# Attention denominators of four key tiles issued together behind the rope products of a score, with a ring of eight exponential pairs

### What does this kernel compute?

```python
for blk in range(seq // Q_BLOCK):
    q0, q1 = blk * Q_BLOCK, (blk + 1) * Q_BLOCK
    s = (jnp.einsum('bhqd,bhkd->bhqk', q_nope[:, :, q0:q1], k_nope[:, :, :q1])
         + jnp.einsum('bhqr,bkr->bhqk', q_rope[:, :, q0:q1], k_rope[:, :q1]))
    s = s.astype(jnp.float32) * scale
    mask = (q0 + jnp.arange(Q_BLOCK))[:, None] >= jnp.arange(q1)[None, :]
    p = jax.nn.softmax(jnp.where(mask, s, -jnp.inf), axis=-1).astype(v.dtype)
    outs.append(jnp.einsum('bhqk,bhkv->bhqv', p, v[:, :, :q1]))
```

### What does the change do?

- The denominators of four key tiles (eight products) are formed together, in the round after the fourth, behind the rope products of the score that is issued ahead and before the value product. The last four of the group's last pair come behind its last value product.
- The ring of exponentials has eight slots in place of four, and an exponential waits for the denominators of the tile eight before it.
- The spreading products go from behind key tiles 1 and 3 to behind 2 and 4 (in the first group from 1 and 2 to 2 and 3). The first logarithm moves behind exponential 3, the second behind exponential 5 (in the first group it stays behind 3), and VectorE's scaling of the output from behind mask 4 to behind mask 5 (in the first group it stays at 3).

```diff
-PT = [17, 0, 2, 36]
+PT = [17, 0, 2, 36, 28, 30, 32, 34]
...
-            if kt >= nkt - 2:
+            if kt >= nkt - 4:
                 return T.full('sum', g, p)
-            return p_used, sum(4 * (2 * i + 1) for i in range(g)) + p * (nkt // 2 - 1) + kt // 2 + 1
+            return p_used, sum(4 * i for i in range(g)) + p * g + kt // 4 + 1
...
+                def denominators(bi):
+
+                    p, k4 = bi // nkt, bi % nkt - 3
+                    if k4 == 0:
+                        claim('sum', g, p)
+                    for k in range(k4, k4 + 4):
+                        if k >= 4 * g:
+                            pe.wait_ge(p_masked, 16 * g + 4 * p + k - 4 * g + 1)
+                        for hl in range(2):
+
+                            quad, m, first = (64 * hl + 32 * (k % 2), 32, k < 2) if g else (64 * hl, 64, k == 0)
+                            qk = P * max(k - 4 * g, 0)
+                            ins = e.matmul(T[('sum', g, p)][quad:quad + m, qk:TG], ONES[:, 0:m], AR[:, PT[(p * nkt + k) % 8] + hl, qk:TG],
+                                           start=first, stop=(k >= nkt - 2 if g else k == 3))
+                    ins.then_inc(T.fills('sum', g, p) if k4 == nkt - 4 else p_used, 1)
+
                 score(*blocks[0])
                 for bi, (p, kt) in enumerate(blocks):
                     if bi + 1 < len(blocks):
                         score(*blocks[bi + 1])
+                    if bi and bi % 4 == 0:
+                        denominators(bi - 1)
...
-                    if kt == 1:
-                        claim('sum', g, p)
-                    if kt % 2 == 1:
-                        for k in (kt - 1, kt):
-                            for hl in range(2):
-
-                                quad, m, first = (64 * hl + 32 * (k % 2), 32, k < 2) if g else (64 * hl, 64, k == 0)
-                                qk = P * max(k - 4 * g, 0)
-                                ins = e.matmul(T[('sum', g, p)][quad:quad + m, qk:TG], ONES[:, 0:m], AR[:, PT[(bi - kt + k) % 4] + hl, qk:TG],
-                                               start=first, stop=(k >= nkt - 2 if g else k == 3))
-                        ins.then_inc(T.fills('sum', g, p) if kt == nkt - 1 else p_used, 1)
-                    if p > 0 and kt in (1, 2 if g == 0 else 3):
-                        spread_sums(p - 1, int(kt > 1))
+                    if p > 0 and kt in (2, 3 if g == 0 else 4):
+                        spread_sums(p - 1, int(kt > 2))
+                denominators(len(blocks) - 1)
...
-                    if bi >= 4:
-                        act.wait_ge(*p_done(g, bi - 4))
-                    pt = PT[bi % 4]
+                    if bi >= 8:
+                        act.wait_ge(*p_done(g, bi - 8))
+                    pt = PT[bi % 8]
...
-                    if p > 0 and kt in (2, 3 if g == 0 else 4):
-                        log_sum_of(g, 2 * p - 2 + int(kt > 2))
+                    if p > 0 and kt == 3:
+                        log_sum_of(g, 2 * p - 2)
+                    if p > 0 and kt == (3 if g == 0 else 5):
+                        log_sum_of(g, 2 * p - 1)
...
-                        if p > 0 and kt == (3 if g == 0 else 4):
+                        if p > 0 and kt == (3 if g == 0 else 5):
                             attention_out(g, p - 1)
```

More of the change, by code:

```diff
@@ L195, in plan_psum @@
                     T.tile(('o', g, p), 4, 2)
-                if kt == 1:
-                    T.tile(('sum', g, p), 6)
+            T.tile(('sum', g, p), 6)
             for hl in range(2):
@@ L1149, in dve_program @@
                         if r >= 0:
-                            pt, q0 = PT[(p * nkt + kt) % 4], P * r
+                            pt, q0 = PT[(p * nkt + kt) % 8], P * r
                             dve.wait_ge(*T.done('s', g, p, kt))
```

### What did one profiled run look like?

The page is one execution under the profiler, slowest core; times in us unless marked ns, Lnnn a source line. Parts: engine busy times, 40 slices in busy tenths (PEclk is TensorE's granted clock), DMA queues, the critical chain, the costliest instruction groups (busy, mean ns, idle before and its releaser), DMA issues.

```text
span 1579.4 us, 21013 instructions; the slowest of 8 cores (1570.9 to 1579.4 us)
## 1 busy us (share of the span) xinstructions
PE 1394.0 (88%) x6804; PEld 595.2 (38%) x6804; DVE 714.8 (45%) x1140; ACT 778.1 (49%) x1224; POOL 81.0 (5%) x156
## 2 busy tenths in 40 slices
PE   2969988999989987998999998799899999988995
PEld 1324433444323443444422344344442234433442
DVE  6544554442653445533444344643354233545234
ACT  2337666133466673413356668341336657756033
POOL 0000000000000000000000000000000000000000
PEclk9989999999999999999999999999999999999998
DMA  7616758897743758788572375978857117565871
GB/s 172 116 32 110 131 94 167 135 153 153 129 122 70 126 103 155 141 154 165 82 151 54 57 134 104 171 129 153 168 83 143 29 37 127 111 119 96 151 135 54
DMA packets 38283, 186.25 MB, mean 118 GB/s; under 512 B 4753, under 2 KB 4881, under 8 KB 21282
## 3 DMA queue, kind: packets, MB, share of 16 engines
q0 software_dynamic: 21888, 152.18, 57.3%
q1 hardware_dynamic: 15954, 32.42, 6.8%
q10 hardware_dynamic: 336, 0.30, 0.1%
HBM read 321.60 MB, written 15.47 MB: 213 GB/s over the span
## 4 chain that ended last, share of the span: by engine, by line
PE 73%; ACT 10%; DVE 9%; issue 6%; DMA 1%; DVEq 0%; ACTq 0%; POOLq 0%
PE psb L390 49%; PE psb L551 4%; PE psb L598 3%; PE psb L520 3%; PE psb L400 2%; PE psb L523 2%; ACT Sbf L790 1%; ACT AR L874 1%; PE psb L562 1%; DVE Sst L1018 1%; PE psb L532 1%; DVE xin L970 1%; ACT R L833 1%; DMA ws<-wstream 1%; PE psb L449 1%
## 5 line engine op out<-in xcount | busy, mean ns | idle before, releaser
L390 PE MATMUL psb<-Rb,ws 128*128 128x512 bf16 x2176 | 501.3, 384 | 23.3 <-ACT TMP L736 10.2
L390 PE MATMUL psb<-AR,ws 128*128 128x512 bf16 x2048 | 465.4, 382 | 29.5 <-DVE R L1232 10.2
L390 PEld LDWEIGHTS psb<-Rb,ws 128*128 128x128 bf16 x2176 | 210.5, 99 | 290.5 <-issue 59.5
L390 PEld LDWEIGHTS psb<-AR,ws 128*128 128x128 bf16 x2048 | 199.1, 98 | 284.0 <-issue 54.4
L874 ACT ACTIVATE AR<-psb 128x1024 bf16<-128x1024 f32 (+3 forms) x160 | 141.8, 895 | 95.7 <-PE psb L523 94.7
L901 ACT ACTIVATE TMP<-psb 128x512 f32<-128x512 f32 x128 | 73.6, 595 | 222.0 <-PE psb L390 218.2
L1249 POOL DMA_DIRECT2D ws<-wstream x152 | 80.8, 532 | 1446.7 <-PE psb L390 1292.9
L1218 DVE TENSOR_TENSOR AR<-TMP 128x512 bf16<-128x512 f32 x128 | 86.0, 689 | 112.9 <-ACT TMP L901 112.6
L819 ACT ACTIVATE AR<-R 128x512 bf16<-128x512 f32 x64 | 40.4, 631 | 159.2 <-DVE R L1232 80.4
L551 PE MATMUL psb<-AR,V 128*128 128x512 bf16 (+3 forms) x320 | 87.8, 357 | 31.9 <-DVE AR L1152 13.3
L520 PE MATMUL psb<-AR,KT 128*128 128x512 bf16 (+3 forms) x320 | 87.8, 357 | 3.3 <-DVE TMP L1140 3.2
(11 more groups left out here) (142 smaller groups left out, 1406.1 us busy)
## 6 DMA issues: line engine op xcount, KB each, us to landing
ws<-wstream POOLq DMA_DIRECT2D x132, 1024.0 KB, 9.7
AR<-x SPq DMA_DIRECT2D x16, 512.0 KB, 13.0
out<-TMP SPq DMA_DIRECT2D x32, 256.0 KB, 4.0
ws<-wstream POOLq DMA_DIRECT2D x8, 768.0 KB, 8.4
R<-h_spill SPq DMA_DIRECT2D x24, 256.0 KB, 4.9
ws<-wstream POOLq DMA_DIRECT2D x8, 512.0 KB, 5.1
ws<-wstream POOLq DMA_DIRECT2D x4, 800.0 KB, 9.4
h_spill<-TMP SPq DMA_DIRECT2D x12, 256.0 KB, 7.4
```

Source lines behind the costliest of these rows:

```text
L390: ins = e.matmul(T[key][0:m, :], wv[:, kc, col0:col0 + m], rhs[kc], start=(kc == 0), stop=(kc == n - 1))
```

### How fast was the old version?

| quantity | before |
|---|---|
| time, median of 3 runs | 1582.93 us (1579.62 to 1583.10) |
| the profiled execution's own time | 1581.24 us |
| its span, slowest core | 1579.4 us |
| TensorE products busy | 1394.0 us, 88% |
| ScalarE busy | 778.1 us, 49% |
| VectorE busy | 714.8 us, 45% |
| granted TensorE clock, by core | 0.970 to 0.974 |
| L562 denominators, 320 products | 128*32 128x512 x216: 23.9 us busy |
| L874 exponentials, 160 | 141.8 us busy, 895 ns each |
| L551 value products, idle before them | 31.9 us |

### What was expected?

TensorE was taken to bound the attention stage, with ScalarE's exponentials only just hidden. Full groups -6.5 us, diagonal groups -3 us and give-back +4 us made -5.5 us, so about 1577.4 us, range 1571 to 1584.

### Faster or slower?

Run time went down by 0.75%.

The changed kernel takes 0.9925 of the time before (95% interval 0.9906 to 0.9943): a median of 1569.45 us beside 1583.01 us of the kernel before in the same job. On 1583 us the ratio is -11.9 us (-9.0 to -14.9). The forecast was -5.5 us.

The account below looks back on a forecast made before the run.

Parts of the forecast that it names:

- TensorE sets the pace: Attention stage: TensorE bounds it, ScalarE's exponentials are only just hidden, and two last-group rounds have no idle row between them.
- a fixed price beside its work: Four denominators behind a value product: 0.41 us, about 0.22 us work and 0.19 us going into and out of narrow form.
- the full groups of four: 24 full groups of four key tiles: 0.32 us saved, 0.05 us taken back, 0.27 us each, 6.5 us together.
- the 16 diagonal ones: 16 diagonal groups of four: about 0.2 us each, 3 us, as a pair's last denominators move into the output-bank wait.
- the give-back: First query group: later spreading product delays two pair boundaries and the stage end by 1.3 us each, costing about 4 us.
- The rival: Every score waits on ScalarE's exponential, later logarithms delay second-group masks, full groups save nothing: about 1586 us; slower given 0.09.

Follow-up runs that it names:

- The place alone: Kernel before with its blocks of four denominator products, for two key tiles, issued behind the next score's rope products, ring of four kept: 0.9929, 1570.01 us beside 1580.79 us.
- the grouping alone: Kernel before with blocks of eight denominator products behind every fourth key tile's value product, and a ring of eight: 0.9939, 1570.83 us beside 1580.79 us.

### Why was the prediction right in its direction and too small by half?

**The main cause.** The kernel is faster because the denominator products of attention take less of TensorE's time: they stand in fewer blocks, and each stands between a score and a value product, where TensorE would partly be waiting anyway, for VectorE at the end of every head pair and for ScalarE or VectorE while they are busy with the logarithms and the scaling. With the later spreading products taken out of the change, place and grouping together brought the kernel to 0.9873 (0.9850 to 0.9896) of the time before, and the attention stages fell by 22.2 us. The place alone brought 0.9929 and 13.2 us, the grouping alone 0.9939 and 12.3 us; in stage time they overlap by 3.3 us, which the timed runs don't resolve. The ring of eight alone brought nothing that can be told from noise (0.9987, 0.9972 to 1.0003). The third part of the change, later spreading products, logarithms and scaling, gives back 9.1 us of stage time (0.0052 by the timed ratios, some 8 us), which leaves the 13.1 us seen between the two traces and the 11.9 us of the timed runs.

**Right: TensorE sets the pace, and a block of narrow products has a fixed price beside its work.** The forecast read 0.41 us for a block of four behind a value product, of which 0.19 us was taken as going in and out, and 0.5 us for a block of eight behind rope products. Measured are 0.41 and 0.63 us for four and eight products behind a value product, and 0.33 and 0.55 us behind rope products. So four products are 0.22 us of work, and the fixed part is 0.19 us behind a value product and 0.11 us behind rope products: there one change of form was already being paid. The Trainium skill, TensorEngine Tiling (Array Packing), Key Properties, says that a change of tiling mode drains TensorE; the trace agrees in that each such change has a price: 0.11 us for the one that a block adds behind rope products, and 0.08 us more for the second one that it adds behind value products.

**Slightly off: the full groups of four.** The forecast took 0.27 us each, 6.5 us in 24 groups. Four rounds fell from 6.10 to 5.75 us, 0.35 us, some 8.4 us. The forecast took 0.05 us of each group back, because the rounds without a block would leave the exponential uncovered; that had the wrong sign. A late exponential shows as 0.37 us instead of 0.32 us from rope product to value product. It comes once in four rounds now and came twice before.

**The step that failed first: "the 16 diagonal ones bring about 0.2 us each, 3 us".** This was the gain that the forecast gave to the groups of key tiles on the diagonal. Without the later spreading products the stages fell by 22.2 us; what is not in the full groups is some 13.8 us, and the forecast had 3 us for it. Two pieces of it can be read from the rows. In the first query group, which has only diagonal tiles, the blocks are 64 columns wide and cost 0.50 and 0.28 us per pair before; now one block runs inside a wait for VectorE, and the stage fell from 52.3 to 48.1 us; part of these 4.2 us may be the clock's, 0.86 before and 0.89 then. In the other groups TensorE waited 0.85 us (2.02 us in the second group) in the round of key tile 5 for ScalarE or VectorE, busy with the logarithms and the scaling. With both parts made, a block of eight in the round before covers 0.54 us of this (0.85 to 0.31 us, 2.02 to 1.48 us). With the place alone a block of four covers 0.32 us of it, and with the grouping alone, where no block stands there, it stays whole. That is nine pairs and 4.9 us, and the forecast did not look at that wait. The rest, from differences at the diagonal, at the stage ends and of the clock, was not isolated.

**The step that failed second: the give-back, "1.3 us each, about 4 us".** This was the price of the later spreading products, logarithms and scaling, and the forecast placed it in the first query group alone. There it was right in kind: two ends of a pair became 1.4 to 1.5 us longer, and putting the chain back early brought 2.5 us. But it brought 4.1, 1.1 and 1.5 us in the other three groups as well. There the same move takes the wait for ScalarE away from the block that would have covered 0.54 us of it. In the second group it lengthens a wait for a mask from 1.47 to 2.45 us in three pairs: on cores that kept a granted clock of 1.00 through the stage this is 2.6 us (60.9 to 63.5 us). The rest of the 4.1 us goes with the clock, which fell to 0.50, 1.2 GHz, for some microseconds in or behind such waits on seven of eight cores; those took 65.3 to 67.0 us for the stage.

The two errors go opposite ways, 12.7 us too little gain and 5.1 us too little loss. That they partly cancelled was luck, and it is why the time came out only 6 us below the forecast (about 1571 us by the ratio, where 1577.4 us was forecast), at the lower edge of the range.

**The rival fell by one half and came true by the other.** The forecast's way to a slower kernel was that fewer denominators in between would leave every score waiting for ScalarE, and that the later logarithms would hold up masks in the second group. The first did not happen: the rounds without a block take 1.29 to 1.34 us beside an exponential of 1.02 us. In two of three the exponential ends about 0.15 us ahead of the value product, so this was near: it costs 0.05 us in one round of four, and no more. The second did: the wait for a mask there is 2.45 us, and was 2.02 us before. It was outweighed, since the stage still fell from 66.6 to 65.7 us.

### What carries over to other kernels?

Read the price of a small block of products from the starts of rows with and without it, in its place, and split it into work and a fixed part; then put it where a change of form is already paid and where the engine is about to wait, for there the work itself is free. Look at every wait of the stage for whether the moved block will cover it, not only at the one that it leaves. A chain across three engines that is moved one or two tiles later is a change of its own: time it alone, since here it cost two fifths of what the rest had gained.

### What did the runs show of the hardware that was not expected?

- Eight products of 32 columns behind products of 64 rows cost 0.55 us, behind products of the full array 0.63 us, and the rope products take 0.32 us whichever form comes next: the change of form is paid once, whatever it leads to.
- The granted clock fell in or behind waits of TensorE of 1.5 to 2.5 us in a busy stage. In the second query group, with three waits of 2.45 us per core, seven of eight cores fell to 0.50 at least once, and one core did not. With three of 2.02 us in the kernel before, all eight fell at least once; with three of 1.47 us, seven fell, each only once, behind the last one. Equal waits were followed by a fall on one core and not on another, so the length of a single wait does not decide it. No run varied the wait alone.
- Single gains of two parts of a change of the same blocks add to 25.5 us of stage time where both together give 22.2 us: most of each survives the other.
